# Expert layer: half of v's columns through a dense coefficient matrix, the rest by gathered half rows

### What is the reference?

```python
q = (hb @ w_query).reshape(PEER_BLOCK, PEER_HEADS, 2, D_KEY // 2)
s = jnp.einsum('thpc,hpnc->thpn', q, sub_keys).astype(jnp.float32)
top_s, top_i = lax.top_k(s, PEER_TOPK)
cand_s = (top_s[:, :, 0, :, None] + top_s[:, :, 1, None, :]).reshape(PEER_BLOCK, PEER_HEADS, -1)
cand_i = (top_i[:, :, 0, :, None] * N_KEYS + top_i[:, :, 1, None, :]).reshape(PEER_BLOCK, PEER_HEADS, -1)
best_s, best_j = lax.top_k(cand_s, PEER_TOPK)
idx = jnp.take_along_axis(cand_i, best_j, axis=-1)
g = jax.nn.softmax(best_s, axis=-1)
u_sel = jnp.take(u, idx, axis=0)
a = jax.nn.gelu(jnp.einsum('thkd,td->thk', u_sel, hb), approximate=False)
v_sel = jnp.take(v, idx, axis=0)
return jnp.einsum('thk,thkd->td', (g * a).astype(hb.dtype), v_sel)
```

### Which lines change?

The columns of `v` are treated in two halves. For the first 1024 columns the kernel builds, for each token tile, a dense matrix of coefficients (128 x 128 keys x 128 tokens; `dense0`, `dense1`), by multiplying two one-hot matrices per token, one of them scaled by its coefficients; and TensorE multiplies it with `v`'s first half, which SyncE loads in 128 tiles of 128 rows x 4 KB, 47 of them twice. One-hots of token tile 0 are made by ScalarE, those of tile 1 by VectorE. The last 1024 columns are still gathered, as half rows of 4 KB: the first 72 slots of tile 0 while `u` rows are still being gathered, weighed by TensorE, and the other 184 after the last `u` row, weighed by VectorE. All 256 gathers of `u` now stand in one order. Three of tile 0's four choices come before its first dot and the fourth after its third; tile 1's come after dots 92, 132, 160 and 192. `u` has 14 row buffers for the rest of tile 0 and 7 for tile 1. The half rows have four buffers, late ones six.

```diff
+        FIRST_TILE, SECOND_TILE = (5, 7, 8, 13, 4, 6, 0, 1, 9, 10, 11, 12, 14, 15), (5, 7, 8, 13, 4, 16, 18)
+        U_BUF = [q if q < 16 else FIRST_TILE[(q - 16) % 14] if q < P else SECOND_TILE[(q - P) % 7] for q in range(U_SLOTS)]
+        V_EARLY = 72
+        V_AFTER = {80 + k: k for k in range(V_EARLY)}
+        CHOOSE_AFTER = dict(zip((2, 92, 132, 160, 192), CHOICES[3:]))
+        COEFS_AFTER = {66: 0, 129: 1, 220: 2, 255: 3}
+        half_of_slot = lambda q: half_rows[q % 4] if q < V_EARLY else LATE_HALVES[(q - V_EARLY) % 6]
+        ALONE_BEFORE, ALONE_BESIDE = 36, 11
+        ALONE = ALONE_BEFORE + ALONE_BESIDE
+        V_LOADS = [(i, (0,)) for i in range(ALONE)] + [(i, (1,)) for i in range(ALONE)] + [(i, (0, 1)) for i in range(ALONE, N_KEYS)]
...
         @block.sync
+            for n, (i, tiles) in enumerate(V_LOADS):
+                if n == 0:
+                    sp.wait_ge(s_wpe, V_EARLY)
+                if n == ALONE_BEFORE:
+                    sp.wait_ge(s_dot, 2 * TILES)
+                if 4 <= n < ALONE_BEFORE:
+                    sp.wait_ge(slab_used, v_used(n - 4))
+                elif n >= ALONE_BEFORE + len(V_SPOTS):
+                    sp.wait_ge(slab_used, v_used(n - len(V_SPOTS)))
...
+                sp.dma_start(v_tile(n), A["peer_v_2"][0][i * P:(i + 1) * P, 0:HALF_D]).then_inc(v_landed(n)[0], 16)
...
         @block.gpsimd
+            def gather_v(q):
...
+                if q >= V_EARLY + 6:
+                    pool.wait_ge(s_wdve, q - 6 - V_EARLY + 1)
+                elif q >= V_EARLY + 4:
+                    pool.wait_ge(s_dot, 2 * TILES)
+                elif q >= V_EARLY:
+                    pool.wait_ge(slab_used, v_used(ALONE_BEFORE - 4 + q - V_EARLY))
+                elif q >= 4:
+                    pool.wait_ge(s_wpe, q - 4 + 1)
+                else:
+                    pool.wait_ge(s_dotted, 4)
...
+            for q in range(7, U_SLOTS):
...
+                gather_u(q)
+                if q in V_AFTER:
+                    gather_v(V_AFTER[q])
+            for q in range(V_EARLY, U_SLOTS):
+                gather_v(q)
...
         @block.scalar
+            def one_hots(g):
...
+                for n in range(4):
+                    s_ = 4 * g + n
+                    for k in range(2):
+                        last = act.activation(hot_of(g, k)[:, n], key_no, ACT.Abs, scale=-1.0, bias=keysT[:, k, s_:s_ + 1])
+                step(last)
+                step(act.activation(one_hot[:, g % 2], one_hot[:, g % 2], ACT.Relu, scale=-1.0, bias=1.0))
+                for n in range(4):
+                    s_ = 4 * g + n
+                    last = act.activation(hot_of(g, 1)[:, n], hot_of(g, 1)[:, n], ACT.Copy, scale=coefT[:, 0, s_:s_ + 1])
+                last.then_inc(s_hot, 1)
...
+            for q in range(48):
+                diagonal(q)
+            gelu_dots(1)
+            exp_gates(2)
+            act.wait_ge(s_coefs, 2)
+            read_keys(0)
+            read_coefs(0)
+            for g in range(GROUPS // TILES):
+                one_hots(g)
+                if g:
+                    read_dense(g - 1)
+                if 48 + g < V_EARLY:
+                    diagonal(48 + g)
...
         @block.vector
+            def one_hots(g):
+                dve.wait_ge(s_dense, g - 1)
+                for n in range(4):
+                    s_ = 4 * (g - GROUPS // TILES) + n
+                    TS(hot_of(g, 0)[:, n], key_no, keysT[:, 2, s_:s_ + 1], None, ALU.is_equal)
+                    last = TS(hot_of(g, 1)[:, n], key_no, keysT[:, 3, s_:s_ + 1], coefT[:, 1, s_:s_ + 1], ALU.is_equal, ALU.mult)
+                last.then_inc(s_hot, 1)
...
+            for g in range(GROUPS // TILES, GROUPS):
+                one_hots(g)
+                if g % 2:
+                    weigh_half_row(done)
+                    done += 1
...
+            for q in range(done, U_SLOTS):
+                weigh_half_row(q)
...
         @block.tensor
+            for q in range(48):
+                weigh_half_row(q)
+            turn_keys(0)
+            turn_coefs(0)
+            for g in range(GROUPS // TILES):
+                dense_group(g)
+                if 48 + g < V_EARLY:
+                    weigh_half_row(48 + g)
+            pe.wait_ge(s_denseR, GROUPS // TILES)
+            for n in range(ALONE_BEFORE):
+                v_product(n)
...
+            for g in range(GROUPS // TILES, GROUPS):
+                dense_group(g)
+                if g % 3 == 2 and (g - GROUPS // TILES) // 3 < ALONE_BESIDE:
+                    v_product(ALONE_BEFORE + (g - GROUPS // TILES) // 3)
+            pe.wait_ge(s_denseR, GROUPS)
+            for n in range(ALONE, len(V_LOADS)):
+                v_product(n)
```

More of the change, by code:

```diff
@@ L131, in build @@
         with nc.sbuf_tensor("lasting", [P, BASE], FP32) as lasting, nc.sbuf_tensor("zone", [P, TOTAL - BASE], FP32) as zone_all:
+            pass
+        with nc.sbuf_tensor("before_dense", [P, X0 + 1024], FP32), nc.sbuf_tensor("dense0", [P, P * N_KEYS], FP32) as dense0, nc.sbuf_tensor("dense1", [P, P * N_KEYS], FP32) as dense1:
             pass
@@ L371, in build @@
-        EXPERT_PHASES = [(hx, table) for hx in range(2 * TILES) for table in ("peer_u_2", "peer_v_2")]
-        half_slice = lambda hx: slice(hx % 2 * HALF_ROWS, (hx % 2 + 1) * HALF_ROWS)
-        row_of = lambda hx, i, n, k: hx % 2 * HALF_ROWS + i * 2 * PAIRS_OF_ROWS + 2 * n + k
-        dots_round, sums_round = (lambda hx, i: 2 * hx * ROUNDS + i), (lambda hx, i: (2 * hx + 1) * ROUNDS + i)
-        BY_PE, BY_DVE = range(0, PAIRS_OF_ROWS, 2), range(1, PAIRS_OF_ROWS, 2)
+        z = diag_at - 8 - 5 * P
@@ new lines, in build @@
+        experts = at(z, TILES, P).bitcast(U32); z += TILES * P
+        coef = at(z, TILES, P); z += TILES * P
+        key_no = at(z, P); z += P
+        z = diag_at
+        diag = at(z, 4, P); z += 4 * P
+        half_rows_no = at(z, TILES, P).bitcast(U32); z += TILES * P
+        coefT = at(z, TILES, P); z += TILES * P
+        assert z <= diag_at + 2 * TILES * CTX
+        keysT = small[:, 40:552].rearrange("p (k s) -> p k s", k=2 * TILES)
+        junk = hot.rearrange("p a b -> p (a b)")
@@ new lines, in build @@
+        U_SPOTS = [base + 4096, base + 6144, half_rows_at, half_rows_at + D, free_row_at] + [n * D for n in range(4)]
+        U_SPOTS += [X0 + n * D for n in range(4)] + [C_AT + TILES * P * N_KEYS // 2, base, base + D]
+        U_SPOTS += [scores_at, scores_at + D, hb_at]
+        u_rows = [at(spot, D) for spot in U_SPOTS]
+        FIRST_TILE, SECOND_TILE = (5, 7, 8, 13, 4, 6, 0, 1, 9, 10, 11, 12, 14, 15), (5, 7, 8, 13, 4, 16, 18)
+        U_SLOTS = TILES * P
+        U_BUF = [q if q < 16 else FIRST_TILE[(q - 16) % 14] if q < P else SECOND_TILE[(q - P) % 7] for q in range(U_SLOTS)]
@@ new lines, in build @@
+        U_SEM = [b if b < 16 else b - 7 for b in U_BUF]
+        U_USE = [U_SEM[:q].count(U_SEM[q]) for q in range(U_SLOTS)]
+        U_BEFORE = [max([k for k in range(q) if U_SEM[k] == U_SEM[q]], default=None) for q in range(U_SLOTS)]
+        half_rows = [at(half_rows_at + n * HALF_D, HALF_D) for n in range(4)]
+        V_EARLY = 72
+        V_AFTER = {80 + k: k for k in range(V_EARLY)}
+        CHOICES = [(t, c) for t in range(TILES) for c in range(4)]
+        CHOSEN = {choice: n + 1 for n, choice in enumerate(CHOICES)}
@@ new lines, in build @@
+        CHOOSE_AFTER = dict(zip((2, 92, 132, 160, 192), CHOICES[3:]))
+        COEFS_AFTER = {66: 0, 129: 1, 220: 2, 255: 3}
+        HALF_ROWS = P // 2
+        half_slice = lambda hx: slice(hx % 2 * HALF_ROWS, (hx % 2 + 1) * HALF_ROWS)
+        dense = [x.rearrange("p (i s) -> p i s", s=P) for x in (dense0, dense1)]
+        GROUPS = TILES * P // 4
+        one_hot = at(D, 2, 2 * 4 * P)
+        hot_of = lambda g, k: one_hot[:, g % 2, k * 4 * P:(k + 1) * 4 * P].rearrange("p (n c) -> p n c", n=4)
@@ L404, in build @@
         following = dict(zip(list(G)[:-1], list(G)[1:]))
+        TURNS = sum(g.turns * g.bodies for g in G.values())
         tile_full = [sem(f"tile_full{i}") for i in range(SLOTS)]
@@ L583, in _ @@
                     sp.dma_start(bonus_row, A["r_k"][0].rearrange("h n -> (h n)").partition_broadcast(P)).then_inc(s_par, 16)
[L584 to L588, removed]
+            for n, (i, tiles) in enumerate(V_LOADS):
[7 more added lines that the diff above has]
+                    sp.wait_ge(slab_used, v_used(n - len(V_SPOTS)))
+                if n >= 4:
+                    sp.wait_ge(*v_landed(n - 4))
+                sp.dma_start(v_tile(n), A["peer_v_2"][0][i * P:(i + 1) * P, 0:HALF_D]).then_inc(v_landed(n)[0], 16)
+            for n, (t, c) in enumerate([(0, 2), (0, 3), (1, 2), (1, 3), (0, 0), (0, 1), (1, 0), (1, 1)]):
+                cols = slice(c * CHUNK, (c + 1) * CHUNK)
+                if n < 4:
+                    sp.wait_ge(s_wdve, U_SLOTS - V_EARLY)
+                else:
+                    sp.wait_ge(s_hb, TILES + n - 1)
```

(178 more changed lines are left out.)

98 lines of the change are left out of this document (63 added, 35 removed).

### What does the profiler show before the change?

How to read it: one execution, slowest core, us unless ns; L and a number is a source line. 1 busy time by engine, 2 the same in 40 slices (tenths; PEclk the granted TensorE clock), 3 DMA queues, 4 the chain that set the end, 5 groups by cost and what they waited for, 6 DMA issues and landing times.

```text
span 3402.5 us, 42238 instructions
## 1 busy us (share of the span) xinstructions
PE 2507.2 (74%) x15833; PEld 1974.7 (58%) x15833; DVE 1781.8 (52%) x2456; ACT 1081.7 (32%) x2108; POOL 2364.1 (69%) x1677
## 2 busy tenths in 40 slices
PE   7999996989999999989999899108503730571077
PEld 5777885779988998889988679103201310230032
DVE  4375656242200223220412446997797879778954
ACT  6444424464444444454546554000000100000000
POOL 7400316859999999987866579886687578568853
PEclk9999997999999999999999999559856965796589
DMA  5684300546655665555544346999999999999998
GB/s 180 206 237 145 105 3 26 185 123 183 185 191 187 183 183 185 187 153 161 161 131 125 117 164 206 396 427 427 427 428 427 427 427 427 428 426 427 427 427 344
DMA packets 241376, 868.10 MB, mean 255 GB/s; under 512 B 18940, under 2 KB 21484, under 8 KB 174886
## 3 DMA queue, kind: packets, MB, share of 16 engines
q0 software_dynamic: 73776, 536.97, 37.5%
q1 hardware_dynamic: 163414, 316.11, 30.6%
q10 hardware_dynamic: 4016, 12.75, 1.3%
HBM read 860.24 MB, written 2.10 MB: 253 GB/s over the span
## 4 chain that ended last, share of the span: by engine, by line
PE 50%; POOL 19%; DMA 11%; DVE 7%; issue 4%; ACT 1%; DVEq 0%; ACTq 0%; POOLq 0%; SPq 0%
PE acc L2022 20%; PE acc L2032 19%; DMA zone<-in_peer_v,zone 10%; POOL lasting L736 10%; POOL zone L736 9%; PE acc L2028 3%; PE acc L2160 3%; PE acc L2586 2%; POOL w_lo L616 1%; DVE lasting L1962 1%; DMA lasting<-in_peer_u,zone 1%; PE acc L2475 1%; DVE zone L1568 0%; PE acc L2069 0%; DVE x_lo L1697 0%
## 5 line engine op out<-in xcount | busy, mean ns | idle before, releaser
L616 POOL TENSOR_TENSOR w_lo<-lasting,w_hi 128x512 fp32r<-128x512 f32 x1024 | 1372.4, 1359 | 276.0 <-ACT w_hi L785 257.3
L785 ACT ACTIVATE w_hi<-lasting 128x512 fp32r<-128x512 f32 (+1 forms) x1184 | 741.3, 631 | 903.6 <-PE acc L2022 457.0
L2586 PE MATMUL acc<-zone,lasting 128*128 128x512 f32 x512 | 256.3, 655 | 694.3 <-ACT lasting L1297 643.4
L2586 PEld LDWEIGHTS acc<-zone,lasting 128*128 128x128 f32 x512 | 105.2, 210 | 841.6 <-ACT lasting L1297 505.2
L2032 PE MATMUL acc<-x_hi,w_hi 128*128 128x256 f32 (+1 forms) x1856 | 305.5, 286 | 11.5 <-DVE x_lo L1697 4.3
L736 POOL DMA_INDIRECT zone<-in_peer_v,zone x128 | 192.2, 1502 | 165.6 <-DVE lasting L1962 73.6
L1932 DVE CUSTOM_DVE_ANT_0 zone<-zone 128x2048 f32<-128x2048 f32 x128 | 293.4, 2292 | 21.9 <-DMA zone<-in_peer_u,zone 7.1
L1932 DVE CUSTOM_DVE_ANT_0 zone<-lasting,zone 128x2048 f32<-128x2048 f32 x128 | 293.5, 2293 | 21.0 <-DMA lasting<-in_peer_u,zone 8.6
L2032 PE MATMUL acc<-x_lo,w_hi 128*128 128x256 f32 (+1 forms) x1856 | 298.6, 283 | 0.0
L2032 PE MATMUL acc<-x_hi,w_lo 128*128 128x256 f32 (+1 forms) x1856 | 298.3, 283 | 0.0
L2586 PE MATMUL acc<-lasting 128*128 128x512 f32 x512 | 247.8, 635 | 64.9 <-DMA zone<-in_peer_v,zone 38.2
(11 more groups left out here) (419 smaller groups left out, 3951.7 us busy)
## 6 DMA issues: line engine op xcount, KB each, us to landing
lasting<-in_w_in SPq DMA_DIRECT2D x200, 512.0 KB, 3.7
lasting<-in_w_up SPq DMA_DIRECT2D x128, 512.0 KB, 3.8
lasting<-in_w_down SPq DMA_DIRECT2D x128, 512.0 KB, 3.6
lasting<-in_w_mix_out SPq DMA_DIRECT2D x32, 512.0 KB, 3.6
lasting<-in_w_out SPq DMA_DIRECT2D x32, 512.0 KB, 3.6
lasting<-in_peer_w_query SPq DMA_DIRECT2D x32, 512.0 KB, 3.7
lasting<-in_w_kv_cross SPq DMA_DIRECT2D x16, 512.0 KB, 3.7
lasting<-in_w_q_cross SPq DMA_DIRECT2D x8, 512.0 KB, 3.7
```

The lines of the kernel that those rows point to most:

```text
L616: pool.tensor_tensor(w_lo[:, k, 0:width], ring[:, slot, s % SLOT_SLABS, 0:width], w_hi[:, k, 0:width].bitcast(FP32), ALU.subtract).then_in ...
L785: act.activation(w_hi[:, s % PARTS, 0:width], ring[:, slot, s % SLOT_SLABS, 0:width], ACT.Copy).then_inc(hi_ready, 1)
L2586: last = pe.matmul(bank(4 * t + c), diag[:, n // 2, k], rows_buf[2 * n + k][:, c * CHUNK:(c + 1) * CHUNK], start=hx % 2 == 0 and i == 0 an ...
```

### How long did it take before?

| | before |
|---|---|
| median of 3 runs | 3405.42 us |
| the profiled execution's own span | 3402.5 us |
| PE busy | 2507.2 us (74%) |
| VectorE (DVE) busy | 1781.8 us (52%) |
| ScalarE (ACT) busy | 1081.7 us (32%) |
| GpSimd (POOL) busy | 2364.1 us (69%) |
| read from HBM | 860.24 MB |

### Faster or slower?

Slower: a run takes 3.3% more time than it did.

The kernel after took 3514.99 us (median of 4 runs, 3509.42 to 3523.31), the kernel before 3403.76 us beside it: a ratio of 1.0329, 95% interval 1.0312 to 1.0347, so 111 us slower.

A forecast was written before the change was run, and what follows sets the result against it. From 2200 us on, transfers at 427 GB/s were taken to bound the kernel: 3405 - 63 for bytes saved + 125 for idle time = 3467 us; predicted 3465 us, range 3375 to 3530.

The forecast's parts named there:

- Bytes: Transfers from 2200 us on: 537 MB become 494 MB, 4 KB pieces taken at 400 GB/s, 63 us saved.
- The stall behind ScalarE's dense groups: GpSimd's u rows 132 to 151, mixed with waiting half rows: 60 us idle, plus 10 for starting that chain.
- the start of the chain: Starting the chain of early half rows and dense groups of token tile 0: 10 us of idle transfer time.
- The chain and VectorE's one-hots after the last dot: After the last dot: coefficient chain some 10 us, then 32 one-hot groups, some 95 us against transfers worth 50, 45 idle.
- that idle time arises in these two places only: Idle time counted at the dense groups and after the last dot, together 125 us; little caught up before the last dot.
- strongest way to the other side: 4 KB pieces at 427 GB/s and one-hots on both engines at half price: 3405 - 100 + 50, near 3355 us.

### Why was the prediction right in direction and short in size?

The prediction was 3465 us, slower by 60; measured were 3515 us, slower by 111. Its frame held: transfers bound this layer, the change saves bytes, and its new order leaves the DMA engines empty for longer than the bytes are worth. The traces give 99 us saved against 213 us of lost transfer time. The main cause is the lost transfer time, in four places: ahead of and between the first dots, behind ScalarE's dense groups, in VectorE's one-hots after the last dot, and at the end, behind TensorE's products. With less engine work in these four together, partly moved and partly left out, and all transfers kept, the kernel took 3381 us, 23 us below the kernel before. The forecast's nearness is in part luck: it had 36 us too little saved and 88 us too little lost, and the two errors partly cancel.

- **Bytes, forecast 63 us, in the trace 99 with the slower rate counted as loss.** The forecast put 4 KB pieces at 400 GB/s, from 115 ns for a 2 KB piece and 307 ns for one of 8 KB. A line between these two gives 179 ns, 366 GB/s, and only 11 us saved, so the 400 does not follow from them. Where only 4 KB pieces moved they moved at 417 to 419 GB/s.
- **The stall behind ScalarE's dense groups, forecast 70 us.** Gathers of u stand in one order with half rows that wait for TensorE's weighing behind those groups. The mechanism was right and is the largest single term: with 64 early half rows, all weighed ahead of the dense groups, the kernel took 51 us less. 79 us of transfer were missing in that stretch, but VectorE, with dots and choices to do, bounded it once the stall was gone (busy 84 and 94 of 100 us). That 79 lies near 70 is luck, for two sizes were off in opposite directions: a group takes 5.5 us, not 6.7 (20 groups are then 110 us for transfers worth 75), and the start of the chain 35 us of waiting in GpSimd, not 10.
- **The chain and VectorE's one-hots after the last dot, forecast 55 us.** 55 us of transfer were missing there. From the first one-hot to the last are 82 us, not 95, with 203 GB/s, worth 39 us at the full rate. Leaving half of the one-hots out took 28 us of work from VectorE, and the kernel took 29 us less.
- **The step that failed: that idle time arises in these two places only.** The forecast said that dots and choices "almost fill the time to the last dot", and drew from it only that little is caught up. But a u row takes VectorE 2.43 us from one dot to the next and the DMA engines 2.46 us (1.05 MB at 427 GB/s). With only u rows to gather there is no room for the choices, which stood between the sums of v before; the first dot starts at 2156.8 instead of 2134.3 us, and 46 us of transfer are missing at the start. Moving two choices behind dots gave back 8.5 us, since VectorE has the same work before the first coefficients; with the first 64 dots also cut to half their width it was 49. The first dot of the kernel before, then the first two of the kernel after:

```profile
2134.32 2.29 DVE L1932 CUSTOM_DVE_ANT_0 zone<-zone 128x2048 f32<-128x2048 f32 x1
```

```profile
2156.82 2.29 DVE L2078 CUSTOM_DVE_ANT_0 zone<-zone 128x2048 f32<-128x2048 f32 x1
...
2159.25 2.29 DVE L2078 CUSTOM_DVE_ANT_0 zone<-zone 128x2048 f32<-128x2048 f32 x1
```

- **The end, not forecast.** VectorE's half rows end at 3474 us, and TensorE, whose products run without a gap from 3233 us on, ends them at 3512. 32 us of transfer are missing in the last 117 us, where the kernel before missed 16 in its last 102; half of the products left out gave 20 us.

The forecast's strongest way to the other side, near 3355 us, had 4 KB pieces at the full rate and one-hots at half their price. The first was nearly so (417 to 419 GB/s), the second in part (ScalarE's group 5.5 us of 6.7 added up, VectorE's one-hots 60 of 82), and the kernel was still slower, because the start and the end, which neither way counts, lose transfer time too, and the chain's start cost 35 us and not 10.

How far a place is the price of the order and how far that of the amount of work was tried only for the start and for the dense groups. For the one-hots after the last dot no other place and no more half-row buffers were tried, so what an order without their stall would give stays open.

ScalarE's group was over-priced by taking 13 durations of 0.39 us one after another. The trace of the kernel after has eight of them in 2.43 us:

```profile
2647.61 0.39 ACT L1384 ACTIVATE lasting<-lasting 128x128 f32<-128x128 f32 x1
2647.90 2.43 ACT L1393 ACTIVATE lasting<-lasting 128x128 f32<-128x128 f32 x8
...
2653.12 0.39 ACT L1384 ACTIVATE lasting<-lasting 128x128 f32<-128x128 f32 x1
```

From one diagonal (L1384) to the next is one group, 5.5 us. The Trainium skill, "ScalarE: Activation LUTs", section "Rules for kernel authors", has about 0.3 us for an activation and 0.83 ns for each element, which an estimate makes 0.41 us for 128 elements. The trace agrees with that for one operation (0.388 us), while independent ones in a row start every 0.29 us.

### What carries over to other kernels?

When transfers bound a kernel, a change that saves bytes has to be priced by what keeps the queues fed: for each stretch set the DMA time of a row beside the time of the engine that frees its buffer, and look for work that used to hide in that engine's slack. One in-order issuer that mixes two streams runs at the pace of the slower one's consumer, so the stream that waits on a long chain must not stand ahead of the one that doesn't. Length times (1 - rate / full rate), window by window, says where transfer time is lost and which engine to look at there. Its sum closes with the measured difference by construction, so it proves no cause, and it does not say what comes back when a stall is removed, because the next bound may lie just behind it. What an engine's work costs is read from the start of one operation to the start of the next: durations that overlap add up to too much, as for ScalarE's group (6.7 us added up, 5.5 in the trace) and VectorE's one-hots (82 us added up, 60 in the trace).

### What did the runs show of the hardware that was not expected?

- Gathers and loads in 4 KB pieces moved at 417 to 419 GB/s, near the 427 of 8 KB rows, while 2 KB pieces, in the weight stream of the kernel before, had 284 GB/s while busy. That stream kept the DMA engines only 56.7% busy, so no run here shows 2 KB pieces with full queues.
- Independent small operations overlap. ScalarE's activations took 0.388 us each and started every 0.29 us. VectorE's one-hots took 0.284 and 0.355 us in turn, and a pair started every 0.46 us: 256 of them add up to 82 us and cover 60.
- GpSimd was busy 0.94 us with a gather after a stall (at 2598 us). From 2900 to 2945 us, with the DMA engines at 427 GB/s, it was busy 2.13 us with each u row and issued one every 2.43 us, about the DMA time of a row (2.46 us). Its busy share there seems to tell more of the transfers than of its own work.
